# One transformer layer on one core: x and weight pieces loaded singly, compressed-branch weights loaded from another queue and later

## The chip, the cores and the metric

The kernel runs on one core of one Trainium2 chip. The metric is the device time of one execution in microseconds. All inputs lie in HBM as float32 when the program starts, and the result goes back to HBM.

## What is computed

The reference is one layer of a hybrid decoder trunk for 256 positions of 1024 channels. Cut to what matters here:

```python
h = rms_norm(x, pre_mix_g)                    # (256, 1024)
mem_n = rms_norm(mem, mem_norm_g)             # (256, 1024)
cols = h @ w_in                               # queries, keys, values, branch and merge gates
# compressed branch: blocks of 32 positions, stride 16, 15 of them per key/value group
kc = gelu(blocks(k_c + pos_k) @ cmp_w1_k) @ cmp_w2_k      # cmp_w1: (2048, 128)
vc = gelu(blocks(v_c + pos_v) @ cmp_w1_v) @ cmp_w2_v
mk, mv = split(mem_n @ w_mem_kv)
# attention in five ways: compressed, selected, window, block (MoBA), memory
merged = sum(sigmoid(gate_i) * (o_i @ w_i))   # three branches
x = x + rms_norm(merged @ w_mix_out, post_mix_g)
f = (silu(h2 @ w_ffn_gate) * (h2 @ w_ffn_up)) @ w_ffn_down
x = x + rms_norm(f, post_ffn_g)
```

## The kernel before

All large products are made of three products each, so that they keep nearly float32 accuracy. Every operand is split into a high part (a cast by ScalarE, ACT) and a low part (operand minus high part, by VectorE, DVE). TensorE (PE) then adds high x high, high x low and low x high into the same PSUM bank: lines 1221 to 1223 in the general case, 1262, 1266 and 1267 in the first block.

**Units.** SyncE (SP) streams all projection weights through four slots of the tile `raw`, in *units* of 1 MB: 4 slices of 128 rows by 512 columns (helper `unit`, line 364). A unit is split in two halves of two slices, and such a *half unit* is what PE consumes at a time, with 12 matmuls for the two row tiles of 128 positions. A slot is loaded again when VectorE has made the low parts of both halves (`free_slot`, the semaphore `lo_done`). A block is 512 columns of output, so two units or four half units. Blocks 0 to 3 are columns of w_in, then comes the memory block (`B_MEMKV`, weights w_mem_kv), then the narrow block (`B_TAIL`, the last 280 attention columns of w_in), then the merge gates, interleaved with the attention jobs, the output projections and the FFN.

**The start.** Block 0 goes in eight *pieces* of one slice each instead of half units, so that work can begin as soon as the first slices are there. For each piece k, ScalarE casts column k of the transposed x (`x_hi`, line 576) and slice k of the weights (`first_hi`, line 542), VectorE makes the low parts (lines 885 and 842), and PE runs six matmuls. A "column" of x is here a slice of 128 channels by 256 positions, 128 KB. ScalarE's own queue loads column 0 together with the gains, then column 1, then columns 2 and 3 in one transfer (lines 520 and 522). SP's queue loads weight slices 0 and 1 singly, slices 2 and 3 in one transfer (lines 371 and 372), then columns 4 to 7 of x and slices 4 to 7 in pairs. Between pieces 5 and 6 PE computes the row of relative biases, which VectorE copies out before it goes on with block 1's low parts.

**The order on SP** after that: unit 2 and 3 (block 1), x itself, units 4 and 5, the bias row out to HBM (`g_scratch`) and the transposed memory, units 6 and 7 (block 3), the memory, the memory weights, then `tb`, the bias matrix read back from HBM (line 399, 1.5 MB), then the narrow block, then the gates. Each unit waits for its slot first, in this order; SP issues nothing past a waiting unit.

**The compressed branch.** Its first-layer weights `cmp_w1_k` and `cmp_w1_v`, 1 MB each, go to the tile `w1`. GpSimd issues these two transfers (line 470) once PE is through with the first block (`mm_done` 4), then the small second-layer weights. In HBM each of the 16 rows that one partition takes is a run of 512 bytes. PE uses `w1` in `compress_1` (line 1350), placed after the third half unit of the memory block. GpSimd later copies the compressed branch's biases out of `tb` into `tbc` (line 480), which VectorE adds at line 1006; the attention jobs read `tb` itself at line 1052.

Transfers raise their semaphore by 16 in all, one by each of the 16 DMA engines; a wait for 16 is a wait for the slowest of them.

Of the kernel before, what the change touches and what calls it, by code (L numbers as in the profile page):

```python
# [32 lines left out]
P = 128  # L33
# [23 lines left out]
SLICE = 512  # L57
# [87 lines left out]
def build_layer(nc, a, out, g_scratch):  # L145
# [9 lines left out]
    w_in, w_memkv = rows("w_in"), rows("w_mem_kv")  # L155
# [3 lines left out]
    with ExitStack() as ctx:  # L159
# [6 lines left out]
        def sem(name):  # L166
            return ctx.enter_context(nc.semaphore(name))
# [99 lines left out]


        xd, xsd, memd, memtd = sem("xd"), sem("xsd"), sem("memd"), sem("memtd")
        xtd = [sem(f"xtd{i}") for i in range(5)]  # L270
        constd = sem("constd")
        sub0d, sub2d = [sem(f"sub0d{i}") for i in range(2)], sem("sub2d")
        posd, biasd, cmpd, gpostd = sem("posd"), sem("biasd"), sem("cmpd"), sem("gpostd")
        grow_done, g_stored, tb_d = sem("grow_done"), sem("g_stored"), sem("tb_d")
        out_d = sem("out_d")
        zeroed = sem("zeroed")
# [29 lines left out]
        def x_columns(k0, k1):  # L306
            return gxt[:, G_ROOM + SEQ * k0:G_ROOM + SEQ * k1].rearrange("p (k n) -> p k n", n=SEQ)
# [45 lines left out]
        @block.sync  # L353
        def _(sp):
            def free_slot(u):
                if isinstance(u, int) and u < RAW:
                    return
                d = u - RAW
                sp.wait_ge(lo_done, 4 * d + 4 if isinstance(d, int) and d < 2 else 2 * d + 2 + IN_PIECES)

            def unit(u, slot, parts):
                free_slot(u)
                for dst, src in parts:
                    sp.dma_start(dst, src).then_inc(loaded[slot], 32 // len(parts))

            def plain(u, src, k0, c0, w=SLICE):
                unit(u, u % RAW, [(raw[:, u % RAW, :, 0:w], src[:, k0:k0 + 4, c0:c0 + w])])


            for s in range(2):  # L370
                sp.dma_start(raw[:, 0, s], w_in[:, s, 0:SLICE]).then_inc(sub0d[s], 16)
            sp.dma_start(raw[:, 0, 2:4], w_in[:, 2:4, 0:SLICE]).then_inc(loaded[0], 32)
            for half in range(2):
                k = 4 + 2 * half
                sp.dma_start(xt0[:, k:k + 2], x_columns(k, k + 2)).then_inc(xtd[3 + half], 16)
                load = sp.dma_start(raw[:, 1, 2 * half:2 * half + 2], w_in[:, k:k + 2, 0:SLICE])
                if half == 0:
                    load.then_inc(sub2d, 16)
                else:
                    load.then_inc(loaded[1], 32)  # L380
            plain(2, w_in, 0, SLICE)
            plain(3, w_in, 4, SLICE)
            sp.dma_start(x0[:], xf).then_inc(xd, 16)

            def projection(b):
                w, c, width = (w_memkv, 0, SLICE) if b == B_MEMKV else \
                    (w_in, SLICE * min(b, B_MEMKV), ATT_TAIL if b == B_TAIL else SLICE)
                for half in range(2):
                    plain(2 * b + half, w, 4 * half, c, width)

            projection(2)
            sp.wait_ge(grow_done, 2)
            sp.dma_start(g_scratch, grow[:]).then_inc(g_stored, 16)
            sp.dma_start(memt0[:], memt).then_inc(memtd, 16)
            projection(3)
            sp.dma_start(mems[:], memf).then_inc(memd, 16)
            projection(B_MEMKV)
            sp.wait_ge(g_stored, 16)
            sp.dma_start(tb[:], bass.AP(g_scratch.tensor, 0, [[1, P], [G_W, BIAS_H], [1, SEQ]])).then_inc(tb_d, 16)
            projection(B_TAIL)  # L400
            u = 2 * B_GATE
            for gate_blocks, weights in (((2, 3, 4, 5), (w_moba, w_mem)), ((0, 1), ())):
                for b in gate_blocks:
                    for half in range(2):
                        plain(u, w_in, 4 * half, C_GATES + SLICE * b)
                        u += 1
                for w in weights:
                    unit(u, u % RAW, [(raw[:, u % RAW, 2 * n:2 * n + 2, :], w[:, :, SLICE * n:SLICE * n + SLICE])
                                      for n in range(2)])
                    u += 1  # L410
            for n in range(2):
                plain(u, w_nsa, 0, SLICE * n)
                u += 1
            for n in range(2):
                for half in range(2):
                    plain(u, w_mix, 4 * half, SLICE * n)
                    u += 1

            def gate_up(i, j, between=None):

                for half in range(2):
                    u, slot = U_GU + 2 * i + half, (2 * j + half) % RAW
                    unit(u, slot, [(raw[:, slot, :, GU_W * c:GU_W * c + GU_W],
                                    w[:, 4 * half:4 * half + 4, GU_W * i:GU_W * i + GU_W])
                                   for c, w in enumerate((w_gate, w_up))])
                    if half == 0 and between is not None:
                        cross(between)

            def cross(i):

                sp.wait_ge(planes_done, i + 1)
                if i:
                    sp.wait_ge(at_done, i)
                sp.dma_start_transpose(crossed[:].rearrange("p h t f n -> p (h t f) n"),
                                       planes[:].rearrange("p h t n -> p (h t n)")).then_inc(crossed_d, 16)

            for i in range(GU_BLOCKS):
                gate_up(i, i % 2, None if i < 4 else i - 4)
            for j in range(2 * KF // 4):
                u = U_DOWN + j  # L440
                cut = []
                for c in (0, 2):
                    n, k = divmod(4 * j + c, KF)
                    cut.append((raw[:, u % RAW, c:c + 2, :], w_down[:, k:k + 2, SLICE * n:SLICE * n + SLICE]))
                unit(u, u % RAW, cut)
                if j % 2 == 0 and j < 8:
                    cross(GU_BLOCKS - 4 + j // 2)

            for t in range(TILES):
                for n in range(2):  # L450
                    c = slice(SLICE * n, SLICE * n + SLICE)
                    sp.wait_ge(fin_done[n], t + 1)
                    sp.dma_start(outf[:, t, c], xs[:, t, c]).then_inc(out_d, 16)
            sp.wait_ge(out_d, 16 * 4)
# [3 lines left out]
        def _(pool):  # L458
# [7 lines left out]
            pool.wait_ge(posd, 16)  # L466
            nc.gpsimd.tensor_copy(gcmp[:, :, :, CMP_POS:CMP_POS + 1], post[:].rearrange("p k (j o) -> p k j o", o=1)).then_inc(cmp_pos, 1)
            pool.wait_ge(mm_done, 4)
            for kv, name in enumerate(("cmp_w1_k", "cmp_w1_v")):
                nc.gpsimd.dma_start(w1[:, kv], a[name][0].rearrange("(j p) n -> p j n", p=P)).then_inc(cmpd, 16)  # L470
            for rep in range(2):
                nc.gpsimd.dma_start(w2k[:, rep, :], a["cmp_w2_k"][0]).then_inc(cmpd, 16)
            nc.gpsimd.dma_start(w2v[:], a["cmp_w2_v"][0]).then_inc(cmpd, 16)
# [44 lines left out]
        @block.scalar  # L518
        def _(act):
            nc.scalar.dma_start(gx[:, 0:G_ROOM + SEQ], gxt[:, 0:G_ROOM + SEQ]).then_inc(xtd[0], 16)  # L520
            for i, (k0, k1) in ((1, (1, 2)), (2, (2, 4))):
                nc.scalar.dma_start(xt0[:, k0:k1], x_columns(k0, k1)).then_inc(xtd[i], 16)
            nc.scalar.preload_act_table(ACT.Sqrt)

            split = [0]
# [7 lines left out]

            def first_hi(k):

                if k < 2:
                    act.wait_ge(sub0d[k], 16)
                elif k in (4, 5):
                    act.wait_ge(sub2d, 16)
                else:  # L540
                    act.wait_ge(loaded[k // 4], 32)
                nc.scalar.activation(wh[:, ring(k // 2), k % 2], raw[:, k // 4, k % 4], ACT.Copy).then_inc(hi_done, 1)
# [29 lines left out]
                ins.then_inc(th_done, 1)  # L572

            def x_hi(k):
                act.wait_ge(xtd[k if k < 2 else 1 + k // 2], 16)
                nc.scalar.activation(xh[:, k], xt0[:, k], ACT.Copy, scale=gcol[:, KD + k:KD + k + 1]).then_inc(xh_done, 1)

            def mem_hi(k):
# [638 lines left out]
        def _(pe):  # L1217
# [123 lines left out]
            def compress_1():  # L1341

                pe.wait_ge(cmp_pos, 2)
                pe.wait_ge(cmp_g, 1)
                pe.wait_ge(qk_ev[0], 1)
                pe.wait_ge(cmpd, 5 * 16)
                for kv in range(2):
                    for j in range(PAIRS):
                        c = 32 * (j % 4)
                        ins = nc.tensor.matmul(ob[c:c + 32, CMP_HID * kv:CMP_HID * (kv + 1)], gcmp[:, kv, j, :], w1[:, kv, j, :],  # L1350
                                               start=(j < 4), stop=(j >= PAIRS - 4))
                ins.then_inc(cmp_pe, 1)
# [283 lines left out]
```

## Time and profile before

| | us |
|---|---|
| median of 3 runs | 411.39 (411.33 to 411.42) |
| the profiled execution, device time | 411.44 |
| its span, first to last instruction | 409.6 |

Mean granted clock of TensorE over the span: 0.999 of full speed. Busy time by engine: PE 401.7 us, ScalarE 233.7, VectorE 264.7, GpSimd 69.8. Over the span the DMA engines moved 81.71 MB, of which SP's queue (q1) carried 76.41, GpSimd's (q0) 4.43 and ScalarE's (q10) 0.56.

How to read it: the profile is one execution. PE, DVE, ACT, POOL and SP are the five engines, and a name with a q behind it (ACTq, SPq) stands for the engine's issuing of transfers. An arrow `out<-in` names the tile written and the tiles read; `w` stands for `w1` and `xlh` holds the high and low parts of x. In timelines a bracket gives the idle time of the engine just before and what ended it.

### The profile page before, as it was taken

Reading aid. Unit: us, or ns where it says so; the run is one execution under the profiler, and the core shown is the slowest. Engines: PE = TensorE matmul, PEld = TensorE weight load, DVE = VectorE, ACT = ScalarE, POOL = GpSimd, SP = SyncE. Lnnn points to the kernel's source line nnn. Section 1 sums busy time; section 2 is a strip of 40 time slices with the busy share of each in tenths; the row PEclk is TensorE's granted clock in tenths of the full one; section 3 lists DMA queues with packets and bytes.
Section 4 is the critical chain, followed back from the end, with each engine's and each line's share of the span. In section 5 each row is a group of like instructions: output and inputs, shape, how many; then the busy total and the mean of one; then the engine's idle time right before and its main releaser. Section 6 shows DMA issues by size and latency. Waiting matters only on the chain.

```text
span 409.6 us, 5700 instructions
## 1 busy us (share of the span) xinstructions
PE 401.7 (98%) x2026; PEld 324.1 (79%) x2026; DVE 264.7 (65%) x454; ACT 233.7 (57%) x402; POOL 69.8 (17%) x105
## 2 busy tenths in 40 slices
PE   7999999999999999999999999999999999999994
PEld 4788888877777777778888888888888888888883
DVE  2864964886767679945876874466556665655434
ACT  4763973579758667555376863545554456445422
POOL 3030030022112211220000013233322222310000
PEclk9999999999999999999999999999999999999999
DMA  8999993536535332358464569387877777765002
GB/s 287 393 342 358 382 368 115 206 102 213 199 102 180 131 104 102 115 197 321 140 206 153 205 205 258 108 228 230 230 215 205 199 207 224 223 214 205 0 2 103
DMA packets 64017, 81.71 MB, mean 199 GB/s; under 512 B 13692, under 2 KB 40872, under 8 KB 63992
## 3 DMA queue, kind: packets, MB, share of 16 engines
q1 hardware_dynamic: 62088, 76.41, 58.3%
q0 software_dynamic: 1344, 4.43, 3.3%
q10 hardware_dynamic: 560, 0.56, 0.4%
q8 instruction: 14, 0.23, 0.2%
q14 instruction: 11, 0.09, 0.1%
HBM read 77.43 MB, written 1.07 MB: 192 GB/s over the span
## 4 chain that ended last, share of the span: by engine, by line
PE 96%; DMA 2%; ACT 0%; DVE 0%; ACTq 0%; DVEq 0%; issue 0%
PE acc L1221 27%; PE acc L1223 27%; PE acc L1222 27%; PE ob L1464 3%; PE sbank L1413 3%; PE ptb L1427 2%; DMA gx<-in_gx 2%; PE acc L1535 1%; PE acc L1536 1%; PE acc L1541 1%; PE acc L1262 1%; PE acc L1266 1%; PE sbank L1334 1%; PE acc L1267 1%; PE ob L1350 0%; PE ob L1376 0%
## 5 line engine op out<-in xcount | busy, mean ns | idle before, releaser
L836 DVE TENSOR_TENSOR wl<-raw,wh 128x1024 fp32r<-128x1024 f32 (+1 forms) x126 | 156.8, 1254 | 89.7 <-ACT wh L532 89.3
L532 ACT ACTIVATE wh<-raw 128x1024 fp32r<-128x1024 f32 (+1 forms) x126 | 130.3, 1046 | 75.8 <-PE acc L1223 67.7
L1221 PE MATMUL acc<-wh,xlh 128*128 128x512 f32 (+1 forms) x352 | 138.5, 394 | 0.0
L1223 PE MATMUL acc<-wh,xlh 128*128 128x512 f32 (+1 forms) x352 | 135.8, 386 | 0.0
L1222 PE MATMUL acc<-wl,xlh 128*128 128x512 f32 (+1 forms) x352 | 135.6, 385 | 0.0
L1221 PEld LDWEIGHTS acc<-wh,xlh 128*128 128x128 f32 x352 | 66.1, 188 | 15.5 <-issue 3.2
L1223 PEld LDWEIGHTS acc<-wh,xlh 128*128 128x128 f32 x352 | 66.1, 188 | 13.5
L1222 PEld LDWEIGHTS acc<-wl,xlh 128*128 128x128 f32 x352 | 66.2, 188 | 12.3
L510 POOL COPY at<-crossed 128x512 uint16<-128x512 uint16 x22 | 23.7, 1124 | 81.0 <-DMA crossed<-planes 81.0
L489 POOL TENSOR_SCALAR sx<-sx,jst 128x256 f32<-128x256 f32 (+1 forms) x48 | 20.4, 437 | 94.5 <-DVE jst L1072 52.6
L1221 PE MATMUL acc<-wh,ah 128*128 128x512 f32 x88 | 34.2, 389 | 0.0
L1222 PE MATMUL acc<-wl,ah 128*128 128x512 f32 x88 | 34.2, 389 | 0.0
L1223 PE MATMUL acc<-wh,al 128*128 128x512 f32 x88 | 34.2, 389 | 0.0
L707 ACT ACTIVATE sx<-sx,jst 128x128 f32<-128x128 f32 (+1 forms) x40 | 17.9, 450 | 8.1 <-DVE jst L1062 8.1
L785 ACT ACTIVATE glu<-acc,rstd 128x256 f32<-128x256 f32 x22 | 10.4, 475 | 16.0 <-PE acc L1223 16.0
L1222 PEld LDWEIGHTS acc<-wl,ah 128*128 128x128 f32 x88 | 16.5, 188 | 3.5
L1223 PEld LDWEIGHTS acc<-wh,al 128*128 128x128 f32 x88 | 16.5, 188 | 3.5
L1221 PEld LDWEIGHTS acc<-wh,ah 128*128 128x128 f32 x88 | 16.5, 188 | 3.4
L505 POOL COPY planes<-glu 128x1024 uint16<-128x1024 uint16 x11 | 13.5, 1223 | 17.2 <-DVE glu L1170 17.2
L1052 DVE TENSOR_TENSOR sx<-sbank,tb 128x128 f32<-128x128 f32 (+1 forms) x40 | 12.4, 352 | 5.2 <-PE sbank L1413 4.3
L685 ACT ACTIVATE pts<-ptb 128x512 f32<-128x512 f32 x16 | 9.6, 599 | 8.4 <-PE ptb L1427 8.3
L1221 PE MATMUL acc<-wh,oh 128*128 128x512 f32 x32 | 13.0, 405 | 0.0
(196 smaller groups left out, 431.5 us busy)
## 6 DMA issues: line engine op xcount, KB each, us to landing
raw<-in_w_in SPq DMA_DIRECT2D x18, 1024.0 KB
raw<-in_w_ffn_gate SPq DMA_DIRECT2D x22, 512.0 KB
raw<-in_w_ffn_up SPq DMA_DIRECT2D x22, 512.0 KB
raw<-in_w_ffn_down SPq DMA_DIRECT2D x22, 512.0 KB
raw<-in_w_mix_out SPq DMA_DIRECT2D x4, 1024.0 KB
raw<-in_w_mem_kv SPq DMA_DIRECT2D x2, 1024.0 KB
raw<-in_w_nsa_o SPq DMA_DIRECT2D x2, 1024.0 KB
raw<-in_w_in SPq DMA_DIRECT2D x3, 512.0 KB, 8.2
```

The source lines that it names most:

```text
L489: ins = nc.gpsimd.tensor_scalar(sx[:, n % 2, lo:hi], sx[:, n % 2, lo:hi], jst[:, 4, n, t:t + 1], 1.0, ALU.mult, ALU.mult)
L505: nc.gpsimd.tensor_copy(planes[:], act_tok.bitcast(U16).rearrange("p t (n h) -> p h t n", h=2)).then_inc(planes_done, 1)
L510: ins = nc.gpsimd.tensor_copy(at[:, j].bitcast(U16).rearrange("p f (t n h) -> p h t f n", t=TILES, h=2)[:, h], crossed[:, h])
L532: nc.scalar.activation(wh[:, k, :, 0:w], raw_part(slot, part)[:, :, 0:w], ACT.Copy).then_inc(hi_done, 1)
L707: ins = nc.scalar.activation(sx[:, n % 2, lo:hic], src[:, n % 2, lo:hic], ACT.Exp, bias=jst[:, 1, n, t:t + 1], scale=SCALE, accum_out=jst[ ...
L836: nc.vector.tensor_tensor(wl[:, k, :, 0:w], raw_part(slot, part)[:, :, 0:w], wh[:, k, :, 0:w].bitcast(F32), ALU.subtract).then_inc(lo_done, 1)
L1052: nc.vector.tensor_tensor(sx[:, n % 2, c0:c1], sbank[:, n % 2, c0:c1], tb[:, bh, c1 - c0 - 1::-1], ALU.add).then_inc(dve_c, 1)
L1221: nc.tensor.matmul(bank[:, 0:w], h[:, k, c], wh[:, slot, s, 0:w], start=first, stop=False)
L1222: nc.tensor.matmul(bank[:, 0:w], h[:, k, c], wl[:, slot, s, 0:w], start=False, stop=False)
L1223: return nc.tensor.matmul(bank[:, 0:w], l[:, k, c], wh[:, slot, s, 0:w], start=False, stop=last)
L1413: ins = nc.tensor.matmul(sbank[:, side, c0:c1], qt[half_rows(side), q, P * t:P * t + P], kt[half_rows(side), k, 0:c1 - c0], start=True, st ...
L1464: ins = nc.tensor.matmul(ob[half_rows(side), c0:c1], v, p, start=(i == 0), stop=(i == count - 1))
```

## The change

Three edits. Weight slices 2 and 3 and x columns 2 and 3 are loaded by one transfer each, with a semaphore of their own, instead of by pairs. The two transfers of `w1` move from GpSimd's queue to SP's, where they stand behind the memory weights and ahead of the narrow block's; their completion gets its own semaphore, `w1d`. The transfer of `tb` moves behind the narrow block's weights.

```diff
-        xtd = [sem(f"xtd{i}") for i in range(5)]
+        xtd = [sem(f"xtd{i}") for i in range(6)]
-        sub0d, sub2d = [sem(f"sub0d{i}") for i in range(2)], sem("sub2d")
-        posd, biasd, cmpd, gpostd = sem("posd"), sem("biasd"), sem("cmpd"), sem("gpostd")
+        sub0d, sub2d = [sem(f"sub0d{i}") for i in range(3)], sem("sub2d")
+        posd, biasd, cmpd, w1d, gpostd = sem("posd"), sem("biasd"), sem("cmpd"), sem("w1d"), sem("gpostd")
...
-            for s in range(2):
+            for s in range(3):
                 sp.dma_start(raw[:, 0, s], w_in[:, s, 0:SLICE]).then_inc(sub0d[s], 16)
-            sp.dma_start(raw[:, 0, 2:4], w_in[:, 2:4, 0:SLICE]).then_inc(loaded[0], 32)
+            sp.dma_start(raw[:, 0, 3], w_in[:, 3, 0:SLICE]).then_inc(loaded[0], 32)
             for half in range(2):
                 k = 4 + 2 * half
-                sp.dma_start(xt0[:, k:k + 2], x_columns(k, k + 2)).then_inc(xtd[3 + half], 16)
+                sp.dma_start(xt0[:, k:k + 2], x_columns(k, k + 2)).then_inc(xtd[4 + half], 16)
...
             projection(B_MEMKV)
+            for kv, name in enumerate(("cmp_w1_k", "cmp_w1_v")):
+                sp.dma_start(w1[:, kv], a[name][0].rearrange("(j p) n -> p j n", p=P)).then_inc(w1d, 16)
+            projection(B_TAIL)
             sp.wait_ge(g_stored, 16)
             sp.dma_start(tb[:], bass.AP(g_scratch.tensor, 0, [[1, P], [G_W, BIAS_H], [1, SEQ]])).then_inc(tb_d, 16)
-            projection(B_TAIL)
...
             pool.wait_ge(mm_done, 4)
-            for kv, name in enumerate(("cmp_w1_k", "cmp_w1_v")):
-                nc.gpsimd.dma_start(w1[:, kv], a[name][0].rearrange("(j p) n -> p j n", p=P)).then_inc(cmpd, 16)
...
-            for i, (k0, k1) in ((1, (1, 2)), (2, (2, 4))):
-                nc.scalar.dma_start(xt0[:, k0:k1], x_columns(k0, k1)).then_inc(xtd[i], 16)
+            for k in range(1, 4):
+                nc.scalar.dma_start(xt0[:, k:k + 1], x_columns(k, k + 1)).then_inc(xtd[k], 16)
...
-                if k < 2:
+                if k < 3:
                     act.wait_ge(sub0d[k], 16)
...
-                act.wait_ge(xtd[k if k < 2 else 1 + k // 2], 16)
+                act.wait_ge(xtd[k if k < 4 else 2 + k // 2], 16)
...
-                pe.wait_ge(cmpd, 5 * 16)
+                pe.wait_ge(cmpd, 3 * 16)
+                pe.wait_ge(w1d, 2 * 16)
```

## Rows read from the trace of the kernel before

**Rows 1.** The page's first part: busy us (share of span) and instructions by engine.

```profile
PE 401.7 (98%) x2026; PEld 324.1 (79%) x2026; DVE 264.7 (65%) x454; ACT 233.7 (57%) x402; POOL 69.8 (17%) x105
```

**Rows 2.** PE's waits: who waited for whom, us in total, times, longest.

```profile
PE acc L1262 <- ACT wh L542: 1.2, 1, 1.2
```

**Rows 3.** The chain of waits, first 22 us: start us, us, what.

```profile
1.19 0.45 ACTq L522
...
1.67 7.15 DMA gx<-in_gx
...
8.84 0.51 ACT xlh L576
9.35 0.53 ACT wh L542
...
9.92 0.73 PE acc L1262 x2
```

**Rows 4.** PE's timeline: start us, us, engine, line, operation, tiles, shapes, count.

```profile
8.33 0.39 PE L1267 MATMUL acc<-wh,xlh 128*128 128x512 f32 x1
...
11.76 0.62 PE L1262 MATMUL acc<-wh,xlh 128*128 128x512 f32 x2
...
13.14 0.62 PE L1262 MATMUL acc<-wh,xlh 128*128 128x512 f32 x2
...
19.38 0.39 PE L1221 MATMUL acc<-wh,xlh 128*128 128x512 f32 x1
...
42.60 0.39 PE L1221 MATMUL acc<-wh,xlh 128*128 128x512 f32 x1
...
63.14 1.95 PE L1350 MATMUL ob<-w,gcmp 128*32 128x128 f32 x64
```

**Rows 5.** ScalarE's timeline, 4 to 59 us, with idle time before in brackets.

```profile
4.29 0.51 ACT L576 ACTIVATE xlh<-gx 128x256 fp32r<-128x256 f32 x1 [0.85 <-DMA gx<-in_gx]
...
11.10 0.62 ACT L542 ACTIVATE wh<-raw 128x512 fp32r<-128x512 f32 x1
...
15.73 2.01 ACT L532 ACTIVATE wh<-raw 128x1024 fp32r<-128x1024 f32 x2 [1.16 <-DMA raw<-in_w_in]
...
39.71 1.06 ACT L532 ACTIVATE wh<-raw 128x1024 fp32r<-128x1024 f32 x1 [4.53 <-DMA raw<-in_w_in]
...
58.84 0.67 ACT L532 ACTIVATE wh<-raw 128x560 fp32r<-128x560 f32 x1
```

**Rows 6.** DMA issues: tiles, queue, count, KB each, median us from issue to landing.

```profile
tb<-g_scratch SPq DMA_DIRECT2D x1, 1536.0 KB, 17.1
...
gx<-in_gx ACTq DMA_DIRECT2D x1, 128.0 KB, 4.0
```

**Rows 7.** ScalarE's queue: packets, MB, share of 16 engines; whole span, to 7.5, to 8.

```profile
q10 hardware_dynamic: 560, 0.56, 0.4%
...
q10 hardware_dynamic: 552, 0.55, 21.1%
...
q10 hardware_dynamic: 556, 0.55, 19.9%
```

**Rows 8.** VectorE's timeline: block 1's and block 3's first low parts, tbc's first reader.

```profile
17.08 1.21 DVE L836 TENSOR_TENSOR wl<-raw,wh 128x1024 fp32r<-128x1024 f32 x1
...
40.80 1.23 DVE L836 TENSOR_TENSOR wl<-raw,wh 128x1024 fp32r<-128x1024 f32 x1 [5.52 <-ACT wh L532]
...
77.77 0.28 DVE L1006 TENSOR_TENSOR xc<-ob,tbc 128x120 f32<-128x120 f32 x1 [0.62 <-PE ptb L1376]
```

**Rows 9.** DMA queues between 24 and 33 us: packets, MB, share of 16 engines.

```profile
q0 software_dynamic: 523, 2.06, 74.4%
q1 hardware_dynamic: 633, 0.74, 29.5%
```

**Rows 10.** Busy us of each engine, clock, DMA share and GB/s, 36 to 48 us.

```profile
36.00:48.00 12.00, 12.00 (x58) 9.90 (x57) 6.61 (x8) 7.47 (x12) 0.00 (x0) 1.00 1.05 392
```

**Rows 11.** SP's timeline: the issue of tb.

```profile
37.69 3.70 SPq L399 DMA_DIRECT2D tb<-g_scratch  x1
```

## The prediction

> **What bounds the kernel now.** The first view to read is the page's share of busy time: TensorE (PE) is busy for 401.7 of 409.6 us [rows 1]. So a change can only help where PE stands still or restarts badly. The second view is the list of PE's waits. It holds one wait of the size that matters: 1.2 us on the split weights of the first block (ACT line 542) [rows 2]. The third view is the chain of waits over the first 22 us, which says what that wait hangs on: the transfer of x columns 2 and 3, issued at 1.67 and landed 7.15 us later at 8.82; then ScalarE's two casts, at 8.84 and 9.35; then PE at 9.92 [rows 3]. In PE's own timeline the last matmul of piece 1 starts at 8.33 and could be followed 0.23 us later, at 8.56. The first of piece 2 starts at 9.92, piece 3 at 11.76, piece 4 at 13.14 [rows 3, 4]. Piece 3, fed without a wait, takes 13.14 - 11.76 = 1.38 us; piece 2 takes 11.76 - 9.92 = 1.84, because after a stop the low parts from VectorE are not ready either. The stop costs (9.92 - 8.56) + (1.84 - 1.38) = 1.82 us in all. That is the most this change can give, since after 13.14 PE waits for nobody.
>
> The profiled execution took 411.44 us, 1.84 more than its span, and 0.05 more than the median of 411.39. A gain in the span is taken off the median unchanged.
>
> **Part 1, x columns and weight pieces one at a time.** Removed: one 256 KB transfer of x on ScalarE's queue and one 512 KB transfer of w_in on SP's. Added: two of 128 KB and two of 256 KB, the same bytes in the same order, and finer semaphores. The issues first. A DMA issue on ScalarE takes 0.45 us [rows 3], so its table load starts 0.45 later; ScalarE sits idle for 0.85 us before its first cast, which hides that [rows 5]. SP pays about the same once, ahead of x columns 4 to 7 and weight pieces 4 to 7. Transfers of this stretch lie in their queues for far longer (columns 2 and 3 for 7.15 us [rows 3]), so I cost it at 0; without that cover it would be at most 0.45.
>
> When does x column 2 land? The trace has no such transfer. The early bound is the landing of column 1 alone, 1.19 + 4.0 = 5.2 [rows 3, 6]; the late bound is 8.82, as now. Between them, the count of packets on ScalarE's queue (q10) decides. It carries 560 packets in all. 552 had started by 7.5 us and 556 by 8.0 [rows 7]: the tail is one of the 16 DMA engines, behind the others, working through one packet in 0.5 / 4 = 0.125 us. A 1 KB row of x is one packet and there are 128 rows per column, so column 3 is 128 / 16 = 8 of them on that engine. Alone, column 2 no longer waits for these eight: 8.82 - 8 x 0.125 = 7.82. I take that value, since it comes from the queue's own tail. The same eight packets are taken from ahead of weight piece 2. The weights were there by the cast at 9.35 now [rows 3], so piece 2 is there by about 8.3, which is when it would be cast.
>
> From the landing on, the steps keep the lengths they have. From ScalarE's start to PE's start is 9.92 - 8.84 = 1.08. So piece 2 starts at 7.84 + 1.08 = 8.92 and, still being a restart, ends at 10.76. Piece 3's column lands at 8.82 as now, and ScalarE, with 0.51 + 0.53 behind it, is free at 8.88. So piece 3's operands come when piece 2's come today: in time for an unbroken run from 9.92 + (1.84 - 1.38) = 10.38. It runs from 10.76, in 1.38. Piece 4 starts at 12.14 instead of 13.14: **a gain of 1.00 us**. If column 2 lands at 7.48 or earlier, piece 2 follows without a stop and piece 3's data set the limit: start 9.92, end 11.76, gain 1.38. If it lands at 8.82, the gain is 0.
>
> What is late next? Piece 4's weights are cast from 11.10 to 11.72 today [rows 5], before 12.14. The first half unit of block 1 starts at 19.38 now [rows 4]. Its weights reach ScalarE at 15.73 and its low part runs on VectorE from 17.08 for 1.21 us, to 18.29 [rows 5, 8]. With a gain of 1.00 PE wants it at 18.38, so it fits with 0.1 to spare. With 1.38 it would be wanted at 18.00; the bias row, which VectorE handles just before, also comes earlier, and after the cast (15.73 + 1.0) the low part can end at about 18.0. Anything beyond 1.38 is stopped there.
>
> **Part 2, the compressed branch's weights (w1, two of 1024 KB) leave GpSimd's queue.** PE is fed later by block 3. Its first half reaches ScalarE only at 39.71 after a wait for the transfer; VectorE's low part ends at 40.80 + 1.23 = 42.03; PE wants it at 42.60 [rows 4, 5, 8]. The slack is 0.57 us, so a gain of 1.00 would be cut to about 0.6 if the supply stood still. The reason is in the queues: between 24 and 33 us w1 on GpSimd's queue (q0) moved 2.06 MB while SP's (q1), which carries the projection weights, moved 0.74 [rows 9]; undisturbed the 16 engines move 392 GB/s [rows 10], 3.5 MB in those 9 us. With w1 gone SP's queue moves some 2.8 MB more there, which is 7 us of its work. Block 3's first half then lands around 39.7 - 7 = 32.7, and the slack there is ample. This part gains nothing of its own; it keeps part 1's gain.
>
> Its costs. On GpSimd two issues vanish, which nobody waited for. On SP two issues of w1 come behind the memory weights and ahead of the narrow block's weights and tb. tb now starts behind SP's waits for two free slots. These come free when VectorE has split block 3's last half, which PE itself needs by 42.60 + 3 x 2.76 = 50.9 (a half unit is two pieces of 1.38). From there, with tb's own 17.1 us to landing [rows 6], it is in by 68.0, and its first reader, VectorE's line 1006, runs at 77.77 [rows 8], 1.0 earlier then; GpSimd's copy between the two has 8.8 us. The narrow block's weights are cast at 58.84 with ScalarE not waiting for a transfer [rows 5]. PE's added wait stands in front of line 1350 at 63.14 [rows 4]; everything on PE queues behind it. tb's present landing, 37.69 + 17.1 = 54.8 [rows 6, 11], bounds w1's new one: w1 takes tb's place in the queue, so by 54.8 less tb's own 1.57 MB (4 us) all that was ahead of it, and w1 as well, has been moved, 50.8, if a byte of w1 costs on SP's queue what it does on GpSimd's. It has runs of 512 bytes, 4096 of them, and the trace shows no run so short on that queue. Cheap end, by q0: 74.4% of 16 engines for 9 us, 107 engine-us for 2.06 MB [rows 9], so 6.8 us for w1. Dear end: each run as dear as one of q10's packets, 0.4% of 409.6 x 16 over 560 [rows 7], 47 ns: 4096 x 47 / 16 = 12 us. I take 6.8, for the same data; at the dear end w1 lands at 56, 6 us before its use at 62.1.
>
> **The sum:** 1.00 from part 1, 0 from part 2: 411.39 - 1.00 = 410.4 us.
>
> **Rivals.**
> (a) *Column 2 comes clearly earlier.* The other 15 engines were nearly through with both columns by 7.5 (552 of 560 packets). If the lagging one lags less when the pieces are cut, column 2 is in before 7.48 and the cap of 1.38 holds: 410.0. Against it: all landings of the first blocks hang on the slowest engine. 22%.
> (b) *A small transfer pays its own start.* If column 3 could only follow column 2 by what column 1 took behind column 0 (5.2 against 4.27, 0.93 us [rows 5, 6]) on top of its present landing, it lands at 9.75, piece 3 starts at 9.77 + 1.08 = 10.85 and takes a restart's 1.84, piece 4 starts at 12.69: gain 0.45, 410.9. For it: column 1's 128 KB did take that long. Against it: that time passed while the queues were full, so it is share of the engines and not a start. The Trainium skill ("DMA: Bandwidth & Descriptors", Anatomy of one DMA, and the rule under Bandwidth) speaks for this rival: about 2 us are fixed in each DMA, so transfers should be batched. By its figure, an estimate, column 3 would land near 10.8 and the kernel would lose 0.6 us. The trace disagrees for queued transfers: 0.93 us is less than the fixed part alone. The chance of (b): 17%.
> (c) *The gain is absorbed downstream.* The low part of block 1's first half has 0.1 us to spare, and if w1's absence does not speed up SP's queue, block 3 takes back what exceeds 0.57; with both, 411.2. Against it: the 2.06 MB against 0.74 of [rows 9]. 9%.
> (d) *Slower: w1 arrives late.* PE stops at line 1350. It decides from a landing of 62.1, that is if w1 needs 6.8 + (62.1 - 50.8) = 18 us of all engines, 70 ns per run; each us past it is lost in full. At 75 ns per run it lands at 63.2 and eats the gain; at 80 ns at 64.5, 412.8 us. For it: w1's runs are the shortest on this queue. Against it: the dear end is 47 ns. 7%.
> That the change does not do what it says would show as the wait at 9.92 unchanged; that is in (c).
>
> **How the numbers follow.** The forecast, a gain of 0.8 to 1.2, has 45%; (a) 22, (b) 17, (c) 9, (d) 7. A measurement of this kernel tells 0.2%, 0.82 us, from no change. Faster than that: (a) and nearly all of the forecast, 0.62. Within it: a bit of the forecast, (b) and (c), 0.31. Slower: (d), 0.07. The range reaches from 409.9, just past (a), to 411.2, which takes in (b) and half of (c).
>
> **What would show it.** In the profile after: the chain's transfer of x ends before 8 us; PE's first wait shrinks to some 0.3 us; the first matmul of piece 4 stands near 12.1 and block 1 starts near 18.4; no wait of PE at line 1350 and none at block 3; the DMA rate at 24 to 34 us back near 390 GB/s; every later PE row about 1.0 us earlier up to the end. I am wrong if column 2 lands after 8.4, if block 1's first half waits for VectorE, or if PE waits for w1.

## The result: 409.88 us, a gain of 1.52 us where 1.00 was forecast

| | us |
|---|---|
| before, median of 6 | 411.40 (411.32 to 411.46) |
| changed, median of 6 | 409.88 (409.68 to 410.07) |
| ratio | 0.9958, 95% interval 0.9941 to 0.9975 (the two medians alone give 0.9963) |
| the profiled execution: device time, span | 410.07, 408.3 |

The kernel became faster, by half as much again as forecast, and the time lies 0.02 us below the stated range. Five more runs of the same kernel, beside runs of the kernel before with a median of 411.55, gave 409.86 (ratio 0.9960, 0.9946 to 0.9973).

The page's busy time and PE's list of waits, the answers to [rows 1] and [rows 2]:

```profile
PE 401.7 (98%) x2026; PEld 324.7 (80%) x2026; DVE 264.2 (65%) x454; ACT 234.2 (57%) x402; POOL 65.9 (16%) x103
```

```profile
PE ptb L1384 <- DVE eps L893: 0.9, 1, 0.9
```

PE has the same work, and its wait of 1.2 us is gone. The one that is left stands ahead of all work. The chain of waits over the first 22 us [rows 3] now runs through no transfer:

```profile
0.93 4.64 PE ptb L1384 x6
5.57 1.12 PE acc L1262 x2
...
14.69 0.53 PE ob L1315 x2
```

PE's timeline, with the starts of pieces 1 to 4, of block 1, of block 3 and of the first use of w1 [rows 4]:

```profile
7.70 0.62 PE L1262 MATMUL acc<-wh,xlh 128*128 128x512 f32 x2
...
9.08 0.62 PE L1262 MATMUL acc<-wh,xlh 128*128 128x512 f32 x2
...
10.45 0.62 PE L1262 MATMUL acc<-wh,xlh 128*128 128x512 f32 x2
...
11.81 0.62 PE L1262 MATMUL acc<-wh,xlh 128*128 128x512 f32 x2
...
18.04 0.39 PE L1221 MATMUL acc<-wh,xlh 128*128 128x512 f32 x1
...
41.26 0.39 PE L1221 MATMUL acc<-wh,xlh 128*128 128x512 f32 x1
...
61.80 0.43 PE L1351 MATMUL ob<-w,gcmp 128*32 128x128 f32 x8
```

Pieces 1, 2 and 3 follow each other in 1.38, 1.37 and 1.36 us: there is no stop and no restart. Piece 4 starts 13.14 - 11.81 = 1.33 earlier, block 1 by 1.34, block 3 by 1.34, and the span of this execution is 1.3 shorter. So the gain is all made before piece 4, and nothing downstream takes any of it back.

ScalarE's and VectorE's rows say what fed this [rows 5, 8]: the casts of columns 2 and 3, and block 1's first cast and low part.

```profile
6.75 0.51 ACT L576 ACTIVATE xlh<-gx 128x256 fp32r<-128x256 f32 x1 [0.42 <-DMA gx<-in_gx]
...
8.12 0.51 ACT L576 ACTIVATE xlh<-gx 128x256 fp32r<-128x256 f32 x1 [0.33 <-DMA gx<-in_gx]
...
14.72 2.00 ACT L532 ACTIVATE wh<-raw 128x1024 fp32r<-128x1024 f32 x2 [1.16 <-DMA raw<-in_w_in]
```

```profile
15.81 2.36 DVE L836 TENSOR_TENSOR wl<-raw,wh 128x1024 fp32r<-128x1024 f32 x2
...
34.96 1.23 DVE L836 TENSOR_TENSOR wl<-raw,wh 128x1024 fp32r<-128x1024 f32 x1 [1.02 <-ACT wh L532]
```

Column 2 is there at about 6.73, not 7.82; column 3 at 8.10, not 8.82; block 1's weights at 14.70, not 15.7. Block 3's first low part ends at 36.19, five us ahead of its use at 41.26, where it had 0.57 before.

### The profile page after: what moved, and what is told of

It is laid out like the page before. It is cut to its first block, busy times and chain, and to the rows that moved or that the text cites. A ratio compares the mean times of both kernels' runs of the same rounds, so it can differ in the third digit from the quotient of the medians.

```text
span 408.3 us, 5704 instructions
## 1 busy us (share of the span) xinstructions
PE 401.7 (98%) x2026; PEld 324.7 (80%) x2026; DVE 264.2 (65%) x454; ACT 234.2 (57%) x402; POOL 65.9 (16%) x103
## 4 chain that ended last, share of the span: by engine, by line
PE 98%; DVE 0%; ACT 0%; DVEq 0%; issue 0%
PE acc L1221 28%; PE acc L1222 27%; PE acc L1223 27%; PE ob L1465 3%; PE sbank L1414 3%; PE ptb L1428 2%; PE ptb L1384 1%; PE acc L1262 1%; PE acc L1266 1%; PE acc L1267 1%; PE acc L1536 1%; PE acc L1542 1%; PE acc L1537 1%; PE sbank L1334 1%; PE ob L1351 0%; PE ob L1377 0%
## 6 DMA issues: line engine op xcount, KB each, us to landing
tb<-g_scratch SPq DMA_DIRECT2D x1, 1536.0 KB, 10.5
```

## Experiments

All times are medians, with the range behind them; ratios are to the kernel before, which, run beside them, gave 411.49 to 411.55. Four kernels first, to take the change apart.

The expectations speak of a lagging DMA engine. In the trace of the kernel before, one packet of SP's queue, started at 4.95, took 1.05 us. Behind it the last of the 16 engines reported its part of columns 2 and 3 0.69 us after the one before it, and its part of x itself (landed at 20.96) 0.93 us after. So the landing of 8.82 that the prediction starts from is that of one late engine; the other 15 were through at 8.13. The first expectation says that this holds for every transfer up to 60 us. It holds for many, but not, for example, for the memory, which landed at 44.96 with 0.12 between the last two.

**Part 1 alone**, w1 back on GpSimd's queue behind block 0, tb back in its place:

```diff
+            for kv, name in enumerate(("cmp_w1_k", "cmp_w1_v")):
+                nc.gpsimd.dma_start(w1[:, kv], a[name][0].rearrange("(j p) n -> p j n", p=P)).then_inc(cmpd, 16)
```

> Part 1 alone: x columns 2, 3 and weight pieces 2, 3 singly; w1 stays on GpSimd's queue and tb where it was. Theory A (the whole gain is the stop ahead of piece 2; moving w1 only keeps it): the start gains as in the full change, 1.3 us at piece 4, and block 3, whose first half unit had 0.57 us to spare, gives part of it back: a new wait of PE near 41 us of 0.3 to 0.9, time 410.2 to 410.9. Rival B (w1's move brings the gain itself): no gain, 411.3 to 411.5. Rival C (the lagging DMA engine of the kernel before, 0.95 us behind in every transfer to 60 us, is gone with the pairs): block 3's transfer lands 0.9 earlier as well, its slack is some 1.5, no new wait, and the time is that of the full change, 409.7 to 410.1.

Measured: 411.31 (411.12 to 411.92), ratio 0.9997 (0.9988 to 1.0006): no gain. PE's timeline at block 3:

```profile
42.94 0.47 PE L1221 MATMUL acc<-wh,xlh 128*128 128x512 f32 x1 [1.10 <-DVE wl L836]
```

The traced execution is the slowest of the eleven, 411.92. In it the start gained (piece 4 at 11.58), and then two waits for low parts, 0.27 us at 35.53 and the 1.10 us at block 3, took it back, more than theory A allowed. Block 3's first half is cast only at 40.47 here, 0.8 later than before, so the 0.57 to spare were gone as well. B, that w1's move brings the whole gain, is left to the next run; C falls.

**Part 2 alone**, x and weight pieces in pairs as before (edits are against the changed kernel from here on; the semaphores go back with them):

```diff
-            for s in range(3):
+            for s in range(2):
                 sp.dma_start(raw[:, 0, s], w_in[:, s, 0:SLICE]).then_inc(sub0d[s], 16)
-            sp.dma_start(raw[:, 0, 3], w_in[:, 3, 0:SLICE]).then_inc(loaded[0], 32)
+            sp.dma_start(raw[:, 0, 2:4], w_in[:, 2:4, 0:SLICE]).then_inc(loaded[0], 32)
...
-            for k in range(1, 4):
-                nc.scalar.dma_start(xt0[:, k:k + 1], x_columns(k, k + 1)).then_inc(xtd[k], 16)
+            for i, (k0, k1) in ((1, (1, 2)), (2, (2, 4))):
+                nc.scalar.dma_start(xt0[:, k0:k1], x_columns(k0, k1)).then_inc(xtd[i], 16)
```

> Part 2 alone: w1 on SP's queue behind the memory weights, tb behind the narrow block; x columns 2, 3 and weight pieces 2, 3 still in pairs. Theory A: the stop ahead of piece 2 stands at 9.9 as before, nothing else bound the time, so 411.3 to 411.5. Rival B: the gain is here, 409.7 to 410.3. On the lagging engine: if it comes with the pairs, the trace shows one packet of about 1 us before 6 us and x columns 2 and 3 landing near 8.8; if it was chance, they land near 8.1 and the time is 410.7 to 410.9.

Measured: 411.01 (410.74 to 411.15), ratio 0.9989 (0.9980 to 0.9998). After the first 2.2 us the trace has no packet over 0.6 us on SP's or ScalarE's queue; ScalarE casts column 2 at 8.20, and piece 2 starts at 9.28:

```profile
9.28 0.73 PE L1262 MATMUL acc<-wh,xlh 128*128 128x512 f32 x2 [0.44 <-ACT wh L542]
```

A gain of 0.5 is more than theory A gave and less than B. The traced execution, 410.78, starts piece 2 0.64 earlier than the trace of the kernel before, has no lagging engine, and has no wait at block 3 that takes this back. Why the kernel before keeps so little of this in an execution without the lag (below, 411.16) the traces show only in part.

**Only x columns singly** (the first half of that edit alone), and then **only weight pieces singly** (its second half alone), both with w1 moved:

> The full change, but weight pieces 2 and 3 stay one transfer; only x columns 2 and 3 come singly. Column 2 is there by about 6.8, so ScalarE's cast of piece 2 waits for the weight pair instead. If the lag comes with the weight pair, that lands at 8.6 and piece 2 starts near 9.3: gain 0.6 to 0.9, 410.5 to 410.8. If the lag comes with the pair of x columns or was chance, the weight pair lands near 7.7 and piece 2 starts near 8.4: gain 1.3 to 1.5, 409.9 to 410.1.

Measured: 410.14 (409.86 to 410.44), ratio 0.9969 (0.9957 to 0.9981). ScalarE's timeline:

```profile
6.95 0.51 ACT L576 ACTIVATE xlh<-gx 128x256 fp32r<-128x256 f32 x1 [0.54 <-DMA gx<-in_gx]
...
8.47 0.51 ACT L576 ACTIVATE xlh<-gx 128x256 fp32r<-128x256 f32 x1 [0.49 <-DMA gx<-in_gx]
```

The weight pair is no hindrance: the cast of piece 2's weights follows at 7.36 without a wait. Cutting x is worth 0.9 us over w1's move alone, and the time is just above the 409.9 to 410.1 expected without the lag.

> The full change, but x columns 2 and 3 stay one transfer; only weight pieces 2 and 3 come singly. Piece 2 waits for the pair of columns. If the lag comes with the pair of x columns, they land at 8.8 and nothing is gained, 411.3 to 411.5. If it comes with the weight pair or was chance, they land at 8.0 to 8.2, piece 2 starts near 9.2: gain 0.6 to 0.8, 410.6 to 410.8.

Measured: 409.82 (409.58 to 411.62), in six runs, but the traced one is the 411.62, with a packet of about 1 us. So this kernel was run again with the second set below. In the first trace columns 2 and 3, still one transfer, are cast from 9.08:

```profile
9.08 0.51 ACT L576 ACTIVATE xlh<-gx 128x256 fp32r<-128x256 f32 x1 [2.71 <-DMA gx<-in_gx]
```

**A second set**, on what had come out unlike the forecast: the lag, the spread, and why uncut x columns should come early. First the kernel before, once more and unchanged:

> The kernel before once more, for a second trace of it. Theory L (the 1.05 us packet that puts one DMA engine behind is a chance event of single executions, and without it block 3's supply bounds the time instead): no packet near 1 us, x columns 2 and 3 land near 8.2, piece 2 starts near 9.3, PE waits 0.1 to 0.7 us at block 3 near 42, and the time is still 411.2 to 411.7. Rival M (the lag belongs to this kernel): columns 2 and 3 again at 8.8, piece 2 at 9.9, no wait at block 3.

Measured: 411.16, one run. After the first 2.2 us no packet over 0.6 us on SP's or ScalarE's queue; the cast of column 2:

```profile
8.54 0.51 ACT L576 ACTIVATE xlh<-gx 128x256 fp32r<-128x256 f32 x1 [2.09 <-DMA gx<-in_gx]
```

That is 0.3 earlier than the same kernel's trace shown ahead of the prediction (8.84), and piece 2 starts at 9.62 instead of 9.92. The lag is thus not in every execution of the kernel, as theory L says. How often it comes is open: of the two traced executions the one with the lag, 411.44, lies near the median of the others (411.40), and the one without it, 411.16, below all six of them. The second half of L fails: there is no wait at block 3 in this trace, the start alone explains the 0.28 us between 411.44 and 411.16. But block 3 is near: its first low part ends at 42.05 and PE uses it at 42.27, so this execution could have kept only 0.22 us more.

The changed kernel, once more and unchanged:

> The changed kernel once more, for its spread and a second trace. Theory L: nearly every execution without the lag, 409.6 to 410.1, and single ones, where the lag falls on column 2, near 410.4. Theory K (what spreads the times within 409.6 to 410.1 is when TensorE's clock rises from 1.2 to 2.4 GHz at the start, since PE no longer stops behind it): the later the rise in the trace, between 5.3 and 7.1 us, the longer piece 0 takes, up to 0.45 us.

Measured: 409.86 (409.60 to 409.89). Column 2 is cast at 6.80, column 3 at 8.33. PE's timeline at pieces 0, 1 and 4:

```profile
5.60 0.73 PE L1262 MATMUL acc<-wh,xlh 128*128 128x512 f32 x2 [0.42 <-ACT wh L542]
...
7.42 0.62 PE L1262 MATMUL acc<-wh,xlh 128*128 128x512 f32 x2
...
11.51 0.62 PE L1262 MATMUL acc<-wh,xlh 128*128 128x512 f32 x2
```

Piece 4 is 1.63 earlier than before, although column 0 came 0.14 later than in the first trace of this kernel (piece 0 at 5.60 against 5.46). The difference is piece 0: 1.82 us here, 7.70 - 5.46 = 2.24 there. This is what theory K says: the trace's record of full clock (2.4 GHz) begins at 4.67 us here, ahead of piece 0, and at 7.08 there, within it.

The kernel with only the weight pieces cut, once more:

> Weight pieces 2 and 3 singly and w1 moved, x columns 2 and 3 still one transfer, once more, since its first trace fell on an execution with the lag. Theory S (which queue gets how much of the engines between 5 and 6 us decides; with single weight transfers ScalarE's queue gets the larger part): without the lag the pair of columns lands at 7.2 to 7.6, piece 2 starts by 8.7 with little or no wait, median 409.7 to 410.1 as for the full change. Rival (the two x transfers are what brings the gain, and the first median was luck): the pair lands near 8.2, median 410.6 to 410.9.

Measured: 410.46 (409.83 to 411.06). The traced execution, 409.83, has the pair of columns at 7.21 and piece 2 at 8.76 without a wait, as theory S has it:

```profile
7.24 0.51 ACT L576 ACTIVATE xlh<-gx 128x256 fp32r<-128x256 f32 x1 [0.81 <-DMA gx<-in_gx]
```

But the other eight lie between 410.0 and 411.06, and the median lies between the two forecasts. So cutting the weights alone brings the full gain in some executions only; what holds the others back was not traced. With x cut as well every one of the eleven measured times is below 410.1.

A tiny transfer put ahead of the weight pair on SP's queue, on top of part 2 alone:

```diff
+            sp.dma_start(small[:, 40:48], gxt[:, 0:8]).then_inc(spare, 16)
             sp.dma_start(raw[:, 0, 2:4], w_in[:, 2:4, 0:SLICE]).then_inc(loaded[0], 32)
```

> Only w1 moved, x and weight pieces 2 and 3 in pairs, and one tiny extra transfer (32 bytes a row) issued by SP ahead of the weight pair, so that everything SP issues from there on is issued some 0.45 us later, as in the full change. If ScalarE's queue gets its larger part because SP's queue is filled later, the pair of x columns lands clearly before 8.2 here too, 7.3 to 7.7, and the time falls to 409.8 to 410.5. If it is the cutting of the weight pair itself that shifts the parts, the columns land at 8.1 to 8.3 and the time is that of w1's move alone, 410.8 to 411.2.

Measured: 410.31 (410.09 to 410.66), ratio 0.9972. Both columns are cast without a wait from 6.35; now the weight pair is late, at 8.03. As a test of later issue it is spoilt, which the queues between 4.5 and 5.5 us show (packets, MB, share of 16 engines):

```profile
q10 hardware_dynamic: 305, 0.29, 82.6%
q1 hardware_dynamic: 131, 0.04, 20.8%
```

SP's queue was not empty. The tiny transfer's 128 rows took its turns: 131 packets with 0.04 MB. The same view between 5 and 6 us, for the first trace of the kernel before and the first of the kernel with only the weights cut:

```profile
q1 hardware_dynamic: 115, 0.23, 60.9%
q10 hardware_dynamic: 114, 0.12, 32.8%
```

```profile
q10 hardware_dynamic: 203, 0.20, 56.7%
q1 hardware_dynamic: 79, 0.13, 36.3%
```

With two pieces to a transfer on both queues they come out nearly even here, 115 against 114, but SP's queue is ahead in the other two traces with pairs on both: 132 against 99 in the kernel before, once more, and 130 against 109 in part 2 alone. With single weight pieces against a pair of columns it is one against two and a half (90 against 207 in the second trace of that kernel); in the changed kernel, single on both, 108 against 140. One reading is that a queue's turn is one row of the transfer, whatever runs it holds. The Trainium skill ("DMA: Bandwidth & Descriptors", Queues, rings and completion order) says that each engine goes round the queues a packet at a time, a packet being several descriptors. That agrees with 115 against 114 if the profile's packet is meant, and not with 132 against 99; that a row makes the packet is my reading. It does not fit the run with only x cut, where two against one was to be seen and 128 against 112 was counted. So this stays open.

**A third set**: when w1 may come, and what piece 0 costs.

> The full change in x and weight pieces, tb in its old place, but w1 stays on GpSimd's queue and is only issued later, when PE has finished block 2 (near 41 us) instead of block 0 (near 18). Theory T (it is the time of w1's transfer, against block 3's, that costs; which queue carries it does not matter): block 3's first half unit is at ScalarE before it is wanted, no wait near 41 us, time as for the full change, 409.6 to 410.1. Rival Q (GpSimd's queue itself is the harm, since it takes 74% of the engines beside SP's): the memory weights behind it come late in the same way, PE waits at the memory block near 52 us, 410.3 to 411.5.

The two transfers leave SP's queue and tb goes back ahead of the narrow block, as in part 1 alone; GpSimd issues them later:

```diff
+            pool.wait_ge(mm_done, 12)
             for kv, name in enumerate(("cmp_w1_k", "cmp_w1_v")):
                 nc.gpsimd.dma_start(w1[:, kv], a[name][0].rearrange("(j p) n -> p j n", p=P)).then_inc(cmpd, 16)
```

Measured: 409.80 (409.62 to 410.06), ratio 0.9961, and no wait of PE but the one ahead of all work. So it is the time of w1's transfer, not its queue; and tb, in its old place here, need not move for it.

The two w1 transfers put behind tb on SP's queue:

```diff
-            for kv, name in enumerate(("cmp_w1_k", "cmp_w1_v")):
-                sp.dma_start(w1[:, kv], a[name][0].rearrange("(j p) n -> p j n", p=P)).then_inc(w1d, 16)
             projection(B_TAIL)
             sp.wait_ge(g_stored, 16)
             sp.dma_start(tb[:], bass.AP(g_scratch.tensor, 0, [[1, P], [G_W, BIAS_H], [1, SEQ]])).then_inc(tb_d, 16)
+            for kv, name in enumerate(("cmp_w1_k", "cmp_w1_v")):
+                sp.dma_start(w1[:, kv], a[name][0].rearrange("(j p) n -> p j n", p=P)).then_inc(w1d, 16)
```

> The full change, with w1 moved on past the narrow block's weights and past tb, so that it comes last in this stretch of SP's queue. It tells how near rival (d) of the prediction was. In the changed kernel the second half of w1 landed at 50.5 and tb at 58.1. With the order turned, tb should land near 50 and w1 near 58 to 59, still ahead of its use near 61.5: no wait, 409.6 to 410.1. If w1 lands after 61.5, PE waits at its line for the difference and the time rises by as much.

Measured: 409.86 (409.74 to 410.11), ratio 0.9963. tb landed at 53.1, three us later than expected. w1's second half was issued at 46.14 and landed 14.2 us later, at 60.3, one to two us later than expected; PE used it at 61.56 without a wait. Rival (d) would have needed w1 more than a microsecond later still.

A tiny transfer behind the first weight piece, so that the later pieces start later:

```diff
             for s in range(3):
                 sp.dma_start(raw[:, 0, s], w_in[:, s, 0:SLICE]).then_inc(sub0d[s], 16)
+                if s == 0:
+                    sp.dma_start(small[:, 40:48], gxt[:, 0:8]).then_inc(spare, 16)
```

> The full change with one tiny extra transfer (32 bytes a row) issued by SP behind weight piece 0, which puts everything SP issues after it 0.45 us later. If the first pieces' landing is a matter of how much else is in the queues, as the run with the tiny transfer ahead of the weight pair suggests, column 0 lands earlier than 4.36 and piece 0 starts up to 0.3 us earlier: 409.5 to 409.8. If their landing is set by the time a first transfer needs anyway, piece 0 starts at 5.4 to 5.6 as now; then the later weight pieces decide, 409.8 to 410.3.

Measured: 410.03 (409.87 to 410.58), ratio 0.9970. Column 0 is cast at 4.49, not earlier than in the changed kernel (4.38 and 4.52). So this does not bring the first column sooner. The 0.15 to 0.17 us that the median lies above the changed kernel's is within the spread of these runs.

> The full change with only one of the three dummy matmuls that run ahead of piece 0 (512 columns instead of 512, 512 and 256). Theory K (with PE no longer stopping in block 0, what PE did before piece 0 shows in the time: its matmuls run at half rate at first): piece 0's and later matmuls are spaced 0.45 us instead of 0.23 for longer, each microsecond of that costs 0.5 us, 410.5 to 412. Rival (the slow start of piece 0 has nothing to do with what PE did before): 409.6 to 410.1 as for the full change.

```diff
-            for w in (512, 512, 256):
+            for w in (512,):
```

Measured: 411.24 (410.79 to 412.36), ratio 1.0000 (0.9991 to 1.0009): the gain is lost, within the noise. The chain, from piece 0 on:

```profile
5.48 1.22 PE acc L1262 x2
6.70 0.43 PE acc L1266
7.13 0.43 PE acc L1267
7.55 0.43 PE acc L1266
7.98 0.43 PE acc L1267
8.41 0.81 PE acc L1262 x2
9.21 0.23 PE acc L1266
```

The matmuls come 0.43 apart until 8.4 and 0.23 from 9.2 on: half rate, 1.2 against 2.4 GHz if the clock is the cause. PE stood idle for 2.47 us ahead of piece 0, where in the changed kernel it was busy with the dummy matmuls. The row of that stretch does not show it. Its columns are the stretch, its length, each engine's busy time and count (PE, PEld, DVE, ACT, POOL), the granted clock, the DMA share and GB/s, and the granted clock stands at 1.00:

```profile
5.00:9.00 4.00, 3.52 (x8) 2.71 (x9) 3.29 (x6) 2.92 (x7) 0.32 (x1) 1.00 1.07 363
```

That 1.00 is no measurement: the view puts 1.00 where the trace has no clock record. The trace's first record, of full clock, begins at 9.03 us here, where the spacing changes from 0.43 to 0.23; for the time ahead of it no level is recorded. In the first trace of the changed kernel the same is seen on a small scale: 0.43 and 0.28 within piece 0 before the steady 0.23, and the record begins at 7.08. So theory K is borne out: what PE did before piece 0 decides, and the clock is the means as far as the start of the record and the halved spacing show it.

## Why the prediction was wrong, point by point

**What bounds the kernel: right.** The stop ahead of piece 2, with the restart that follows it, was worth 1.82 us, and it is the whole of the gain. The changed kernel's second trace has 1.63 of the 1.82 at piece 4; piece 0's later start (0.23) makes up the rest to within 0.04.

**Column 2's landing: the step that failed.** 7.82 was forecast, and 6.73 and 6.78 were measured. The method, eight rows at the spacing of the queue's tail off the present landing of 8.82, was wrong in both numbers. The 8.82 belonged to one execution with a lagging engine; the same kernel without it has 8.5, and part 2 alone, with the same start, 8.2. And the spacing of 0.125 us was that of one late engine's tail, when the others had all but finished ScalarE's queue. With only x cut, column 3's eight rows took 8.47 - 6.95 = 1.52, or 0.19 each; in the changed kernel 1.37. Off an undisturbed 8.2 to 8.5 this makes 6.7 to 7.0. That the two corrections meet the measured 6.73 does not explain the spread between executions, which may hang on the shares of the two queues and stays open. With the forecast's own steps a landing before 7.48 means no stop at piece 2, and the gain it forecast for that case was 1.38.

**The cap of 1.38: wrong, for the same reason.** It rested on column 3 at 8.82 and on block 1's weights at 15.73. The lagging engine delayed both: column 3 by 0.69, the time by which it was behind the others, and block 1's weights by some 0.6 to 0.9 (they reach ScalarE at 15.11 in the other trace of the kernel before and at 14.83 in part 2 alone). Rival (a), at 22%, had the right course and this cap, 410.0, and the range ended just past it, at 409.9. Of 1.38 the changed kernel's first trace used 1.33, but its matmuls in piece 0 ran slowly; the second used 1.63.

**Part 2's term of 0: too simple.** It was to gain nothing and only keep part 1's gain. Without w1's move the gain of part 1 is 0.2 and within the interval of no change; the forecast left 0.6. Alone w1's move brought 0.5, where 0 was forecast. What each part is worth depends on the other: cutting first brings 0.2 and w1's move on top of it the rest, w1's move first brings 0.5 and cutting on top of it some 1.1 (411.01 to 409.88).

**Its costs: right in size.** w1 was put at 50.8; its second half was issued at 34.72 and landed 15.8 us later, at 50.5:

```profile
w<-in_cmp_w_k SPq DMA_DIRECT2D x1, 0.5 KB, 14.1
w<-in_cmp_w_v SPq DMA_DIRECT2D x1, 0.5 KB, 15.8
```

(The view gives the size of one row's run here.) Between 42 and 49 us SP's queue moved 2.05 MB, mostly in packets of 2 KB, so w1's 2.1 MB took some 7 us, where 6.8 was taken. Its runs of 512 bytes did not travel singly, as the dear end had it: the queue has no packet of that size. (The prediction's remark that no run so short stands on that queue is wrong: it has packets of 256 bytes, though only later than 60 us.) tb landed at 47.56 + 10.5 = 58.1, inside its bound of 68.0. SP's queue moved 3.37 MB between 24 and 33 us instead of 0.74:

```profile
q1 hardware_dynamic: 2220, 3.37, 105.9%
```

So block 3 was cast at 33.87 instead of 39.71, as soon as ScalarE was free and without a wait for the transfer, for which 32.7 was forecast.

**The rivals.** (b) fell: column 3 landed at 8.10 to 8.31, not at 9.75, and 1.37 to 1.53 us behind column 2. With it fell, for these transfers from ScalarE's queue, the reading of the Trainium skill's fixed 2 us ("DMA: Bandwidth & Descriptors", Anatomy of one DMA, where the figure is fitted to transfers that GpSimd issues) as a charge on each of several queued transfers. (c) fell for the full change and is what happens to part 1 alone. (d) fell with w1 eleven us early.

## What to carry to other kernels

A landing read from one trace may contain a chance: where all but one of the engines of a transfer are in, ask what the estimate becomes without the straggler, and let the range reach there. Two limits can stand nearly level, as the start and block 3 did here; then each half of a change alone shows little or nothing, and only both together pay. Bulk weights wanted late should be issued late: here either queue did, as long as w1 did not travel ahead of block 3.

## What the runs showed that was not expected

A packet of about 1 us, at 4.95 and at 4.78, put one engine behind in one trace of the kernel before and in one of the kernel with only the weights cut, and was absent from the other trace of each. How a transfer is cut on one queue changes how fast the other queue's transfer moves: 99 to 114 packets of x in the same microsecond with weight pieces in pairs, 203 and 207 with single ones. And the two dummy matmuls taken away ahead of piece 0 are worth 411.24 - 409.88 = 1.4 us in the changed kernel, where PE no longer stops in block 0; what they are worth in the kernel before was not run.
